# Three channel groups of the GLU while the token tiles come in, the first convolution inside the fourth group, and new ends around attention

### Which function is being tuned?

```python
h = rms_norm(x, g_pre_mix)
z = h @ w_in
q, k, v, glu_in, z_ga, z_gc = split(z, [1536, 3072, 4608, 6656, 7680])
y_attn = dilated_attention_mixer(q, k, v, rel_bias_table, w_attn_out)
# conv mixer
u, gate = split(glu_in + b_glu)
u = u * sigmoid(gate)
u = causal_depthwise_conv(u, w_dw, width=31) + b_dw
y_conv = silu(layer_norm(u, g_ln, b_ln)) @ w_conv_out + b_conv_out
# merge, then the FFN
merged = sigmoid(z_ga) * y_attn + sigmoid(z_gc) * y_conv
x = x + rms_norm(merged @ w_mix_out, g_post_mix)
x = x + rms_norm(swiglu_ffn(rms_norm(x, g_pre_ffn)), g_post_ffn)
```

### What does the change do?

In the first part:

- The gain of the norm (gbc1) was loaded as a 512 KB array. Now one row of it (4 KB) is loaded, spread over the partitions by two products with a column of ones, and copied from PSUM. Tiles 4 and 5 are asked for only when tile 1 has been squared.
- Groups 0, 1 and 2 are now made while the own tiles come in. The order is written out for each engine. The first two products come after tile 3, and the halo products of a group directly behind its last product. There is a third uT buffer, a third wcv buffer and a fourth buffer for the GLU weights (wg), in memory that other data use later.
- Group 3 is the first group behind that. The convolution of group 0 is cut into its four steps, which stand behind four of the products of group 3; the convolution of group 1 follows group 3. The 15 halo tiles are spread over 20 product steps where they were spread over 24. GpSimd makes the convolution weights of group 1 too.

At the start of attention, ScalarE loads the table of Exp ahead of the loop, and VectorE makes the convolution's statistics after the first group's score additions, where it made them before them.

At its end, the six gate tiles that leave PSUM early are all evacuated by ScalarE as exp(-z), and GpSimd adds 1 and raises to the power -1; ScalarE's sigmoids begin with the fourth pair. VectorE's first pair of mix products stands ahead of the last normalisation of attention, and tc's first buffer lies elsewhere.

```diff
 def evac_on_dve(n):
-    return n % 3 == 2
+    return n % 3 == 2 and n < STEP0[NU]
...
+        self.grow = over(self.nc, "grow", [1, 1024], F32, self.o_wq)
+        self.gone = over(self.nc, "gone", [1, 128], F32, self.o_wq + 4096)
...
-        self.uT = [A.alloc("uT%d" % i, [128, NPH, HU + TP], BF16) for i in range(2)]
+        self.uT = [A.alloc("uT%d" % i, [128, NPH, HU + TP], BF16) for i in range(3)]
...
+        self.wcv += [over(self.nc, "wcv2", [128, NPH * NM, 128], BF16, self.o_wq)]
+        self.wcv_slot = [2 if c == 2 else c % 2 for c in range(KC)]
...
+        self.wg += [over(self.nc, "wglu3", [128, 2, 1024], BF16, self.o_bias)]
+        self.wg_slot = [0, 1, 2, 3, 0, 1, 2, 0]
...
-    def own_order(self):
-
-
-        out = [("t", n) for n in range(6)]
-        n = 6
-        for tt in range(4):
-            for c in (0, 1):
-                out.append(("g", c, tt))
-                for k in range(2):
-                    if n < 17:
-                        out.append(("t", n))
-                        n += 1
-        return out + [("g", 0, -1), ("g", 1, -1)]
+        nstep = 4 * (KC - 3)
+        self.halo_step = {(3 + i * nstep // 15 // 4, i * nstep // 15 % 4): 17 + i for i in range(15)}
+
+    def own_order(self, engine):
+
+        text = {
+            "PE": "t0 t1 t2 t3 g00 g10 t4 t5 t6 t7 g01 g11 t8 t9 g20 g21 t10 t11 g02 t12 t13 g12 t14 t15 g22 t16 g03 g0h "
+                  "g13 g1h g23 g2h",
+            "ACT": "s0 s1 s2 e0 s3 e2 g00 s4 s5 g10 e4 s6 s7 e6 s8 g01 s9 g11 s10 e8 s11 g20 s12 g21 e10 s13 g02 s14 "
+                   "e12 s15 g12 s16 e14 g22 e16 g03 g0h g13 g1h g23 g2h s17 s18 s19",
+            "DVE": "s0 s1 s2 e1 s3 e3 g00 s4 s5 g10 e5 s6 s7 e7 s8 g01 s9 g11 e9 s10 s11 g20 g21 e11 s12 g02 s13 e13 "
+                   "s14 g12 s15 e15 g22 s16 g03 g0h g13 g1h g23 g2h s17 s18",
+        }[engine]
+        out = []
+        for word in text.split():
+            if word[0] == "g":
+                out.append((word[0], int(word[1]), -1 if word[2] == "h" else int(word[2])))
+            else:
+                out.append((word[0], int(word[1:])))
+        return out
...
-        e.dma_start(out=self.gbc1[:, :], in_=self.gbc_d[:, 3, :]).then_inc(*tk.dma("gbc1", 0))
-        for n in range(1, 6):
+        e.dma_start(out=self.grow[:, :], in_=self.gbc_d[0:1, 3, :]).then_inc(*tk.dma("gbc1", 0))
+        for n in range(1, 4):
             self.pA_load(e, n)
         e.dma_start(out=self.vecT[:, :, :].rearrange("p a b -> p (a b)"), in_=self.vecT_d).then_inc(*tk.dma("vec", 0))
         e.dma_start(out=self.bdw[:, :], in_=self.bdw_d).then_inc(*tk.dma("bdw", 0))
         e.dma_start(out=self.cmask[:, :], in_=self.cmask_d).then_inc(*tk.dma("cm", 0))
+        e.wait_ge(*tk.at("sq", 1))
+        for n in range(4, 6):
+            self.pA_load(e, n)
         for n in range(6, 22):
             self.pA_load(e, n)
             if n == 11:
...
-        for n in range(19):
+        for n in range(17):
             power(n)
-            if n in (1, 3, 5):
-                load_wg(n // 2)
+            if n in (0, 1, 5, 15):
+                load_wg((0, 1, 5, 15).index(n))
         e.wait_ge(*tk.at("mask", NPH - 2))
         for q in range(4):
             self.pA_weights(e, 0, q)
-        load_wg(3)
+        power(17)
+        power(18)
+        for q in range(4):
+            self.pA_weights(e, 1, q)
         e.wait_ge(*tk.at("us0", 1))
-        for c in range(2, KC + 2):
-            if c + 2 < KC:
-                load_wg(c + 2)
+        for c in range(3, KC + 2):
...
+        e.wait_ge(*tk.at("gone"))
+        e.wait_ge(*tk.at("gbc1"))
+        for half in range(2):
+            ins = e.matmul(self.bank[half][:, :], self.gone[:, :], self.grow[:, half * 512:(half + 1) * 512],
+                           start=True, stop=True)
+        ins.then_inc(*tk.inc("gps"))
         e.wait_ge(*tk.at("identb"))
-        for step in self.own_order():
+        for step in self.own_order("PE"):
             if step[0] == "t":
                 transposes(step[1])
             else:
                 glu(step[1], step[2])
-        for c in range(2, KC):
+        for c in range(3, KC):
             for tt in (0, 1, 2, 3, -1):
                 glu(c, tt)
                 if self.halo_tile(c, tt) is not None:
                     transposes(self.halo_tile(c, tt))
+                if c == 3 and tt != 0:
+                    conv(0, (tt - 1) % 5)
             for q in range(4):
                 conv(c - 2, q)
         for step in self.tail_order():
...
+        e.wait_ge(*tk.at("gps"))
+        e.tensor_copy(out=self.gbc1[:, :], in_=self.pst[0][:, :]).then_inc(*tk.number("gbs", (), "vset", 1))
...
+                if c == 3 and tt != 0:
+                    squares(0, (tt - 1) % 5)
             for q in range(4):
                 squares(c - 2, q)
                 if q == 1:
...
-        e.wait_ge(*tk.at("acc_sum"))
-        e.wait_ge(*tk.at("mean"))
-        e.tensor_copy(out=self.rstd_s[:, :], in_=self.bank[7][64:128, 0:TP]).then_inc(*tk.inc("msq"))
-        e.tensor_tensor(out=self.lt1[0][0:64, 0:TP], in0=self.mean_s[:, :], in1=self.mean_s[:, :],
-                        op=ALU.mult).then_inc(*tk.inc("m2"))
-        e.wait_ge(*tk.at("m2"))
-        e.wait_ge(*tk.at("msq"))
-        e.scalar_tensor_tensor(out=self.rstd_s[:, :], in0=self.rstd_s[:, :], scalar=LN_EPS, in1=self.lt1[0][0:64, 0:TP],
-                               op0=ALU.add, op1=ALU.subtract).then_inc(*tk.inc("var"))
...
+        e.wait_ge(*tk.at("minus"))
+        for it in range(NPRE - 1):
+            for which in range(2):
+                raw = self.gate_raw(it, which)
+                e.wait_ge(*tk.at(*evac_key(STEP0[NU] + 2 * it + which)))
+                e.tensor_scalar(out=raw, in0=raw, scalar1=1.0, scalar2=None, op0=ALU.add
+                                ).then_inc(*tk.number("gate1", (it, which), "vones", 1))
+                e.wait_ge(*tk.at("gate1", it, which))
+                e.tensor_tensor(out=raw, in0=raw, in1=self.stat[:, 3, 61:62].broadcast_to([128, 512]),
+                                op=ALU.pow).then_inc(*tk.number(("sga", "sgc")[which], (it,), "vones", 1))
...
+            if u == NU:
+                e.activation(out=dst, in_=src, func=AF.Exp, scale=-1.0).then_inc(*tk.inc("pja", i))
+            else:
+                e.activation(out=dst, in_=src, func=AF.Identity).then_inc(*tk.inc("pja", i))
...
+        e.activation(out=self.stat[:, 3, 62:63], in_=self.one[:, 0:1], func=AF.Exp).then_inc(*tk.inc("table2"))
         for G in range(NG):
...
+    def conv_stats(self, e):
+
+        tk = self.tk
+        e.wait_ge(*tk.at("acc_sum"))
+        e.wait_ge(*tk.at("mean"))
+        e.tensor_copy(out=self.rstd_s[:, :], in_=self.bank[7][64:128, 0:TP]).then_inc(*tk.inc("msq"))
+        e.tensor_tensor(out=self.lt1[0][0:64, 0:TP], in0=self.mean_s[:, :], in1=self.mean_s[:, :],
+                        op=ALU.mult).then_inc(*tk.inc("m2"))
+        e.wait_ge(*tk.at("m2"))
+        e.wait_ge(*tk.at("msq"))
+        e.scalar_tensor_tensor(out=self.rstd_s[:, :], in0=self.rstd_s[:, :], scalar=LN_EPS, in1=self.lt1[0][0:64, 0:TP],
+                               op0=ALU.add, op1=ALU.subtract).then_inc(*tk.inc("var"))
...
+            if G == 0:
+                self.conv_stats(e)
...
         for gi in GROUPS[NG - 1]:
             evac_pv(gi)
+        self.mix_products(e, 0)
...
-        for it in range(32):
+        for it in range(NPRE - 1, 32):
...
+    def gate_out(self, it, which):
+
+        return self.gate_raw(it, which) if it < NPRE - 1 else (self.sga, self.sgc)[which][it % 2][:, :]
+
+    def mix_products(self, e, it):
+
+        tk = self.tk
+        p0, i = it % 2 * 4, it % 2
+        e.wait_ge(*tk.at("ya", it))
+        e.wait_ge(*tk.at("sga", it))
+        e.tensor_tensor(out=self.ta[i][:, :], in0=self.bank[p0 + 2][:, :], in1=self.gate_out(it, 0),
+                        op=ALU.mult).then_inc(*tk.inc("ta", it))
+        e.wait_ge(*tk.at("yc", it))
+        e.wait_ge(*tk.at("sgc", it))
+        natural = lambda a: a.rearrange("p (i f) -> p f i", f=NPH)
+        e.scalar_tensor_tensor(out=natural(self.tc[i][:, :]), in0=self.phases(self.bank[p0 + 3][:, :]),
+                               scalar=self.vcol(it // 4, 6), in1=natural(self.gate_out(it, 1)), op0=ALU.add,
+                               op1=ALU.mult).then_inc(*tk.inc("tc", it))
+
+    def mix_sum(self, e, it):
+
+        tk = self.tk
+        c, tt = divmod(it, 4)
+        e.wait_ge(*tk.at("ta", it))
+        e.wait_ge(*tk.at("tc", it))
+        e.tensor_tensor(out=self.mT[:, c, tt * 512:(tt + 1) * 512], in0=self.ta[it % 2][:, :],
+                        in1=self.tc[it % 2][:, :], op=ALU.add).then_inc(*tk.inc("mT", it))
+
     def p4_vector(self, e):
-        tk = self.tk
-        for it in range(32):
-            c, tt = divmod(it, 4)
-            p0 = it % 2 * 4
-            i = it % 2
-            e.wait_ge(*tk.at("ya", it))
-            e.wait_ge(*tk.at("sga", it))
```

(77 more changed lines are left out.)

22 lines of the change are left out of this document (13 added, 9 removed).

### Where does the old version spend its time?

The page is one execution under the profiler, slowest core; times in us unless marked ns, Lnnn a source line. Parts: engine busy times, 40 slices in busy tenths (PEclk is TensorE's granted clock), DMA queues, the critical chain, the costliest instruction groups (busy, mean ns, idle before and its releaser), DMA issues.

```text
span 1353.3 us, 24887 instructions; the slowest of 8 cores (1344.3 to 1353.3 us)
## 1 busy us (share of the span) xinstructions
PE 1300.2 (96%) x9112; PEld 716.8 (53%) x9112; DVE 669.2 (49%) x772; ACT 536.5 (40%) x867; POOL 374.8 (28%) x427
## 2 busy tenths in 40 slices
PE   2969999999999999999999999999999999999997
PEld 1535556766766766766444444544444444444443
DVE  4758993266666666678634446832212432122123
ACT  4724533366676577576421123621112321111111
POOL 3737870055165165151000002611101210000000
PEclk9989999999999999999999999999999999999999
DMA  9576732233144133286351105348744113444111
GB/s 237 179 154 190 191 98 70 54 91 76 41 103 94 41 91 82 48 161 196 78 94 16 20 12 140 141 76 152 134 78 76 47 63 65 77 77 79 27 52 62
DMA packets 65558, 127.38 MB, mean 94 GB/s; under 512 B 5648, under 2 KB 40480, under 8 KB 65312
## 3 DMA queue, kind: packets, MB, share of 16 engines
q0 software_dynamic: 21344, 51.91, 23.4%
q1 hardware_dynamic: 42656, 68.65, 15.6%
q10 hardware_dynamic: 1440, 5.24, 1.3%
HBM read 155.06 MB, written 22.63 MB: 131 GB/s over the span
## 4 chain that ended last, share of the span: by engine, by line
PE 91%; DMA 3%; DVE 2%; issue 2%; ACT 1%; SPq 1%; POOL 0%; DVEq 0%; ACTq 0%; POOLq 0%
PE ps L320 69%; PE ps L1719 11%; PE ps L1405 4%; PE ps L1138 3%; DMA xin<-x_own 2%; PE ps L1113 2%; DMA u<-u_d 1%; PE ps L1708 1%; SPq L443 1%; PE ps L557 1%; PE ps L1601 1%; DVE xsp L760 0%; DVE wcv L744 0%; DMA u_d<-uT 0%; DVE uT L779 0%
## 5 line engine op out<-in xcount | busy, mean ns | idle before, releaser
L320 PE MATMUL ps<-h2T,wf 128*128 128x512 bf16 x1408 | 304.2, 379 | 0.0
L320 PEld LDWEIGHTS ps<-h2T,wf 128*128 128x128 bf16 x1408 | 137.6, 98 | 166.3
L320 PE MATMUL ps<-hT_own,wq 128*128 128x512 bf16 x768 | 176.9, 382 | 3.6 <-DVE qT L1265 2.0
L1772 DVE TENSOR_TENSOR aT<-sgf,ps 128x512 bf16<-128x512 f32 x88 | 60.5, 687 | 237.1 <-PE ps L320 237.1
L1736 ACT ACTIVATE sgf<-ps 128x512 f32<-128x512 f32 x88 | 52.5, 597 | 245.0 <-PE ps L320 245.0
L1719 PE MATMUL ps<-wf,aT 128*128 128x512 bf16 x660 | 144.1, 379 | 0.0
L1306 DVE SCALAR_TENSOR_TENSOR tmp<-ps,bias 128x1024 f32<-128x1024 f32 x96 | 113.0, 1219 | 52.5 <-PE ps L1113 51.8
L320 PE MATMUL ps<-hT_own,wglu 128*128 128x512 bf16 (+1 forms) x640 | 119.6, 341 | 3.0 <-DVE uT L779 2.6
L320 PEld LDWEIGHTS ps<-hT_own,wq 128*128 128x128 bf16 x768 | 71.9, 98 | 86.1 <-issue 8.4
L320 PE MATMUL ps<-hT_own,hT_halo 128*128 128x512 bf16 x512 | 116.3, 380 | 0.0
L320 PE MATMUL ps<-wq,hT_own 128*128 128x128 bf16 x1536 | 105.5, 222 | 0.0
(11 more groups left out here) (151 smaller groups left out, 1789.4 us busy)
## 6 DMA issues: line engine op xcount, KB each, us to landing
wf<-w_f POOLq DMA_DIRECT2D x55, 512.0 KB, 6.3
wq<-w_qkv POOLq DMA_DIRECT2D x12, 768.0 KB, 7.9
xin<-x_own SPq DMA_DIRECT2D x16, 512.0 KB, 11.8
x<-x_own SPq DMA_DIRECT2D x16, 512.0 KB, 17.4
y<-x SPq DMA_DIRECT2D x15, 512.0 KB, 2.6
bias<-bias SPq DMA_DIRECT2D x12, 512.0 KB, 6.4
xin<-x_halo ACTq DMA_DIRECT2D x10, 512.0 KB, 5.7
u_d<-uT SPq DMA_DIRECT2D x8, 520.0 KB, 4.8
```

Source lines behind the costliest of these rows:

```text
L320: ins = e.matmul(out, l, r, start=(start and i == 0), stop=(stop and i == len(pairs) - 1))
L1772: e.tensor_tensor(out=self.aT[:, j, qq * 512:(qq + 1) * 512], in0=self.sgf[n % 2][:, :], in1=self.bank[self.p6_pair(n) + 1][:, :], op=ALU. ...
```

### What were the times without the change?

| what | value |
|---|---|
| time, median of 3 runs | 1356.75 us (1355.21 to 1357.28) |
| the profiled execution | 1354.89 us, span of its slowest core 1353.3 us |
| spans of the 8 cores | 1344.3 to 1353.3 us |
| mean granted TensorE clock | 0.993 to 0.997 |
| TensorE matmuls busy | 1300.2 us, 96% of the span |
| VectorE, ScalarE, GpSimd busy | 669.2, 536.5, 374.8 us (49%, 40%, 28%) |
| chain that ended last | PE 91%, DMA 3%, DVE 2%, issue 2% |

### What did the forecast say?

The prediction took TensorE, busy for 96% of the span, as the bound, so only its idle time could be gained: 8 + 7 + 2.5 + 1.5 - 1 = 18 us, giving 1339 us, range 1329 to 1349.

### Faster or slower?

Slower: a run takes 36.3% more time than it did.

| | before | after |
|---|---|---|
| time, median of 4 runs | 1355.98 us (1353.35 to 1357.28) | 1847.05 us (1845.31 to 1848.79) |
| ratio | | 1.3625 (95% interval 1.360 to 1.365) |
| span of the slowest core | 1353.3 us | 1847.2 us |
| GpSimd busy | 374.8 us | 872.8 us |
| TensorE busy | 1300.2 us | 1319.8 us |

The account below looks back on a forecast made before the run.

Parts of the forecast that it names:

- an unlikely way to lose: End of attention: late convolution copies plus GpSimd's powers holding the mix over 10 us, about 1360 us; chance of slower 0.05.
- 8 us of gain forecast beside the tiles: First part, while own tiles come in: 2 us from the first wait plus 6 us of later waits filled with products.
- 6 us of it: First part: of 12.9 us other tile waits, earlier products and four more at hand should fill 6 us.
- The 2 us at the very start: Before the first scaled tile: the 512 KB gain leaves the queue, cutting the first wait by an estimated 2 us.
- The convolution's wait: Before the first convolution: of 10.18 us waiting for the spread copy, 7 us expected to go, about 3 to stay.
- 1 us was set for a busier VectorE: A loss of 1 us set against the gains, since VectorE has more halo tiles in each group.
- 1.5 us of the 2.0 us for qT: Start of attention: 1.5 us of TensorE's 2.0 us wait for qT expected to go.
- 2.5 us were forecast for the wait for tc: End of attention: the 3.1 us wait for tc should nearly go, a gain of 2.5 us.

### Why was the prediction wrong?

The forecast was 1339 us, 18 us below the kernel before. Measured were 1847 us, 491 us above 1356. Of the loss 469 us hang on six powers on GpSimd, for which the forecast's sum had no term.

**The main cause: a power on GpSimd.** The change evacuates six gate tiles as exp(-z) and lets GpSimd make the sigmoid, an addition and a power -1 over 128x512 float32. Each power took 82 us, six in a row 491.8 us, and VectorE's mix products wait for them, so that TensorE stood idle for 465.4 us. With the old end of attention and all the rest of the change the kernel took 1382.6 us. With the power replaced by a product and nothing else changed, the operation took 1.04 us, and the kernel 1378.0 us: 469 us of the loss hang on this one operation. The Trainium skill, GPSIMD Engine Reference, section 3.1, gives about 2.6 cycles per element for a tensor-tensor operation, an estimate of 1.1 us for 512 columns at its clock of 1.2 GHz. The product agrees with it (1.04 us); the power took over seventy times that, so in this kernel the figure could not be carried from the product to the power.

The forecast named these powers, but only as an unlikely way to lose, and put "more than 10 us" on them. That step failed: the kernel had so far raised only single columns to a power on GpSimd, and the forecast gave six such operations on 512 columns each no price. The price could be bounded from the kernel before, in which GpSimd adds and raises one column of statistics to a power for every tile (its timeline, one tile of the first part):

```profile
72.20 0.22 POOL L481 TENSOR_SCALAR stat<-stat 128x1 f32<-128x1 f32 x1
72.57 0.57 POOL L484 TENSOR_TENSOR stat<-stat,nhalf 128x1 f32<-128x1 f32 x1
```

The power of one column takes 0.35 us more than the addition. If all of that is paid per column, 512 columns are 179 us, a bound and no measurement; the measured 82 us are 0.16 us a column. Even a tenth of the bound, 18 us a tile, makes 108 us for six, and no chance of 0.92 for faster can stand beside that.

**The first part: 8 us of gain forecast beside the tiles; it lost 28 us.** On the slowest core the first part, up to the first score of attention, took 284.3 us for 256.2; by the median of the 8 cores 282.6 for 249.3. What the 28 us are made of, from the two traces: 12.0 us more waiting for tiles behind the first one, 12.7 us of products at a lower clock, 15.3 us more waiting for uT and 1.3 us at the start, against 10.2 us for the spread copy and about 3 us of smaller things gained.

The forecast took TensorE's idle time beside the tiles as free to be filled with products of a third group, and expected 6 us of it to go; it grew by 12.0. That idle time belongs to a chain: square on ScalarE, power on GpSimd, scaling on VectorE, transpose, evacuation. The change puts the gating of products (ScalarE's sigmoid and VectorE's multiplication) between the squares, and each engine works through its own order: in the trace after, ScalarE sat idle for 8.67 us until the first product had ended, with tile 4's square behind it. TensorE waited for scaled tiles in 12 places where it had waited in 2 (24.9 us for 13.7), and for evacuated ones 4.1 us for 11.2.

With the old end of attention and the new first part the kernel took 1382.6 us, 26 us above the one before. With squares and scalings also moved ahead of the gating it took 1371.3 us, though the waits for tiles only changed their kind (5.6 us for scaled and 20.5 us for evacuated ones) and the clock did not recover. With TensorE's order changed as well, six transposes first and then mostly single products between them, the other engines following, it took 1356.6 us, as before the change. So about 11 us are the order on ScalarE and VectorE, and about 15 us that on TensorE (by the length of the first part on the median core, 283.1, 269.2 and 259.3 us in these three kernels, it is 14 and 10); of the latter it is not shown what the single products did and what the six transposes. With the third group taken out from beside the tiles in that last kernel it took 1358.7 us, so the third group is not the cause. Asking for two of the tiles earlier changed next to nothing (1381.7 us).

**The clock was left out.** The granted clock was 0.80 on average from 25 to 50 us, where it was 0.93 before, and the 512-column products in the first part took 411 ns on average for 382, and kept TensorE busy for 128.8 us where it was 116.1: 12.7 us, nearly half of the 28. With squares and scalings moved ahead they still took 412 ns; with single products between transposes, 391 ns, at a granted clock of 1.00 from 25 to 50 us. That the scattered waits lower the clock fits these rows: a pair of products behind five waits in 11 us took 9.49 us at a granted clock of 0.74, and a pair behind one wait 7.07 us at full clock. The Trainium skill, TensorE: Matmul & The Clock Gate, section HAM oscillation — how this bites in real kernels, describes that waits between bursts put the array back to 1.2 GHz, so that each next burst starts cold; this trace agrees with it in these two pairs.

**The 2 us at the very start went the other way.** The 512 KB gain did leave the queue. In its place stand a wait of 5.5 us for the one row, 3.75 us of float32 products and a copy of 1.23 us, and the first transpose began at 12.09 us, where it began at 10.78.

**The convolution's wait: better than forecast, and given back.** Of 10.18 us for the spread copy 3 were forecast to stay; none did. But 7 us was too much to expect of it in any case: that wait was 10.2 us on only two of the 8 cores and 2.9 to 5.6 on the others, one of which, with 4.2 us, had a span of 1350.9 us where the slowest had 1353.3. With 3 us left on every core the slowest would still take 1349.7 us, so that the forecast's own step was worth 3.6 us of the metric (an estimate from the spans and waits of the 8 cores).

And waits for uT rose from 2.6 to 17.9 us, where 1 us was set for a busier VectorE. Two of them show why:

```profile
119.45 5.61 PE L320 MATMUL ps<-hT_own,wglu 128*128 128x512 bf16 x16 [5.46 <-DVE uT L811]
...
200.87 6.25 PE L320 MATMUL ps<-hT_own,wglu 128*128 128x512 bf16 x32 [7.91 <-DVE uT L811]
```

In the first TensorE waited 5.5 us. VectorE's small casts before the change, and then after it:

```profile
71.59 0.20 DVE L733 CAST smean<-stat 128x64 bf16<-128x64 f32 x1 [0.17 <-DVE stat L727]
71.70 0.19 DVE L733 CAST ssq<-stat 128x64 bf16<-128x64 f32 x1
...
113.59 2.17 DVE L765 CAST smean<-stat 128x64 bf16<-128x64 f32 x1 [0.17 <-DVE stat L759]
115.68 2.39 DVE L765 CAST ssq<-stat 128x64 bf16<-128x64 f32 x1
```

And GpSimd's beside them, the convolution weights of group 1, which the change gave it:

```profile
107.73 10.29 POOL L776 TENSOR_TENSOR wcv<-wtap,mask 128x1280 bf16<-128x1280 f32 x4
```

The casts took nearly as long as one of these four (2.6 us), as if each had waited for one to end, and the second ended with the last of them. The same two casts took 2.17 to 2.18 and 2.39 to 2.40 us in every kernel measured here in which GpSimd makes these weights beside them. The Trainium skill, SBUF — State Buffer, section Who interferes with whom, tells of a port pair that VectorE and GpSimd hold in turn for a whole instruction, and not by shares; these rows agree with it, though no run here took the weights away. The other is VectorE's wait for the taps of a later group (idle time and releaser in brackets):

```profile
198.20 1.49 DVE L776 TENSOR_TENSOR wcv<-wtap,mask 128x1280 bf16<-128x1280 f32 x1 [9.84 <-DMA wtap<-wtap]
```

They were asked for at 183.02 us and took 15.08 us to land, in a stretch (140 to 200 us) in which the core moved 11.7 MB, 9.0 MB before. TensorE waited 7.9 us there. In the kernel with single products between the transposes the waits for uT are still 16.8 us, and that is about the size of what it fails to gain. That closer packing of the halo tiles is what crowds that stretch was not tried by itself.

**The start of attention, and the order at its end.** At the start 1.5 us of the 2.0 us for qT were forecast. That wait and one of 1.7 to 1.9 us for kT stand on all 8 cores before and on none after, where three of the 8 wait for V instead (0.3 to 2.0 us). The stretch of attention became 1.5 us shorter on the slowest core, which hit the forecast by luck: by the median of the 8 cores it is 387.1 us for 392.8, and 387.3 to 388.5 in the six other kernels with the new start. So it gained 4 to 6 us, more than forecast; no run has the new start by itself.

At the end 2.5 us were forecast for the wait for tc. The powers turned that into the loss of this change. With a product for the power, so that six sigmoids are not computed, the kernel was 4.6 us below the one with the old end, with overlapping intervals, and the wait for tc was 0.6 us for 2.5. From the first product of the mix to the end it took 702.2 us by the median of the 8 cores, for 704.9 before the change: 2.7 us less, about what was forecast. That holds only for an operation as cheap as that product.

### What carries over to other kernels?

Before a function moves to another engine over a whole tile, find its price per column there: a one-column use in the same trace, set against an addition of the same shape, gives a bound, and if that bound is larger than the slack, the change is not a forecast of a gain. Idle time of TensorE that belongs to a chain over several in-order engines could not be filled here from TensorE's side alone: what its new work makes the others wait for must stand behind the next links of the chain in their orders. Add to new short waits what the products behind them lose at the lower clock, 12.7 us here. And read a wait on every core before it is counted: one that only the slowest core has is worth no more than the distance to the next slowest.

### What did the runs show of the hardware?

GpSimd's power over 128x512 float32 with a broadcast exponent took 81.94 to 82.01 us in all six cases, the product with the same operands 1.04 to 1.13 us, and the addition of a constant 1.5 us. VectorE's casts of 128x64, 0.19 to 0.20 us alone, took 2.17 and 2.39 us beside GpSimd's operations of 2.6 us. A pair of 512-column products took 9.49 us at a granted clock of 0.74 and 7.07 us at full clock.
